# Hybrid encoder step on eight cores: the first loads reordered, and the prefix normalisation and first weight splits placed at other units

### What does this kernel compute?

```python
n = rmsnorm(h, L['g_mix'])
g_a, g_b, g_c = split(sigmoid(n @ w_in[:, 0:OFF_SC]), 3)
s_b, s_c, s_h = split(n @ w_in[:, OFF_SC:OFF_Z], 3)          # mixer A
u, new_sc = causal_dwconv(s_c * s_h, st_sc, L['sc_conv_w'])
y_a = (s_b * u) @ L['w_sc_out']
z = n @ w_in[:, OFF_Z:OFF_XBC]                               # mixer B
xbc = silu(causal_dwconv(n @ w_in[:, OFF_XBC:OFF_DT], ...))  # x, B, C
dt = softplus(n @ w_in[:, OFF_DT:OFF_CF] + dt_bias)
ys, new_ssm = ssd_scan(xs, dt, a, bm, cm, st_ssm)
y_b = (rmsnorm per group of ys * silu(z)) @ L['w_ssm_out']
c_a, c_g = split(n @ w_in[:, OFF_CF:N_IN], 2)                # mixer C
v, new_cf = causal_dwconv(c_a * sigmoid(c_g), st_cf, ...)    # 31 taps
y_c = silu(layernorm(v)) @ L['w_cf_out']
h = h + (g_a * y_a + g_b * y_b + g_c * y_c) @ L['w_o']
# then ConvFFN, per-layer inputs, final rmsnorm
```

### What does the change do?

Tile 0 is fetched in two halves, each behind a half of x, and TensorE waits for the second half of the tile only before its second half of products. The blocks of xp follow tiles 3, 7, 11 and 15 in place of 4, 8, 12 and 16, the constants follow tile 10 in place of 7, and the large table is issued by ScalarE once the second half of x has landed. The steps of the prefix rows move: squares one unit earlier; mean after unit 20 (was 21); root after 22 (was 23); scaling after units 22, 23, 25, 26, 28, 29, 31, 32 (was 24 to 31); low part after units 25, 26, 28, 29, 31, 32, 34, 35 (was 25 to 32). The splits of the weights of units 44 and 45 follow units 39 and 40 (was 42 and 43).

```diff
     for k in range(KD):
-        place(6 + 4 * (k // 2), k % 2, ("p_sq", k))
-    place(21, 0, ("p_mean",))
-    place(23, 0, ("p_rstd",))
+        place(5 + 4 * (k // 2), k % 2, ("p_sq", k))
+    place(20, 0, ("p_mean",))
+    place(22, 0, ("p_rstd",))
     for k in range(KD):
-        place(24, k, ("p_n", k))
-        place(25, k, ("p_lo", k))
-    place(U_PRE - 2, 0, ("split", U_PRE))
-    place(U_PRE - 1, 0, ("split", U_PRE + 1))
+        place(25 + 3 * k // 2, 0, ("p_lo", k))
+    for k in range(KD):
+        place(22 + 3 * k // 2, 0, ("p_n", k))
+    place(U_PRE - 5, 0, ("split", U_PRE))
+    place(U_PRE - 4, 0, ("split", U_PRE + 1))
...
-            half = KD * T // 2
+            half, wh = KD * T // 2, KD * P // 2
             for b in range(2):
                 sp.dma_start(h_res[:, b * half:(b + 1) * half], A["xw"][:, b * half:(b + 1) * half]).then_inc(S(f"x_in{b}"), 16)
+                sp.dma_start(w_raw[0][:, b * wh:(b + 1) * wh], A["w"][0, :, b * wh:(b + 1) * wh]).then_inc(S("w_in0" if b else "w_first"), 16)
             for q, (n, i, nk, k0) in enumerate(TILES):
+                if q == 0:
+                    continue
...
-                if q in (4, 8, 12, 16):
-                    b = q // 4 - 1
+                if q in (3, 7, 11, 15):
+                    b = q // 4
...
-                if q == 7:
+                if q == 10:
                     sp.dma_start(cst[:, :], A["cst"]).then_inc(S("cst_in"), 16)
...
-                    pe.wait_ge(S(f"w_in{q % NR}"), 16 * (q // NR + 1))
+                    if q == 0:
+                        pe.wait_ge(S("w_first"), 16)
+                    else:
+                        pe.wait_ge(S(f"w_in{q % NR}"), 16 * (q // NR + 1))
                     for kk in range(nk):
                         k = k0 + kk
+                        if q == 0 and kk == nk // 2:
+                            pe.wait_ge(S("w_in0"), 16)
...
             load(tab[:, 0:KD], A["tab"][:, 0:KD], "g_in")
-            load(tab[:, KD:NTAB], A["tab"][:, KD:NTAB], "tab_in")
...
             for b in range(2):
                 act.wait_ge(S(f"x_in{b}"), 16)
+                if b:
+                    load(tab[:, KD:NTAB], A["tab"][:, KD:NTAB], "tab_in")
                 A_(sq_w[:, b * half:(b + 1) * half], h_res[:, b * half:(b + 1) * half], ACT.Square).then_inc(S("sq_w"), 1)
```

### What does the profiler show before the change?

How to read it: one execution, slowest core, us unless ns; L and a number is a source line. 1 busy time by engine, 2 the same in 40 slices (tenths; PEclk the granted TensorE clock), 3 DMA queues, 4 the chain that set the end, 5 groups by cost and what they waited for, 6 DMA issues and landing times.

```text
span 812.8 us, 14061 instructions; the slowest of 8 cores (805.1 to 812.8 us)
## 1 busy us (share of the span) xinstructions
PE 788.6 (97%) x5739; PEld 770.0 (95%) x5739; DVE 400.5 (49%) x850; ACT 252.6 (31%) x452; POOL 144.2 (18%) x240
## 2 busy tenths in 40 slices
PE   6999899999999999999999999999999999999995
PEld 5999899999999999999999997988999999999995
DVE  1433752275978787878723212254611255553124
ACT  1332333266332323232322402542600232331032
POOL 0000201012333333242201330032000022220000
PEclk7999999999999999999999868999999999999998
DMA  8997762011010101010175413555588599977762
GB/s 267 336 319 224 241 206 73 27 52 53 27 53 27 52 28 53 27 50 30 42 209 191 146 62 122 164 164 173 182 252 262 157 313 311 322 257 258 243 195 83
DMA packets 35488, 127.03 MB, mean 156 GB/s; under 512 B 4192, under 2 KB 5344, under 8 KB 34528
## 3 DMA queue, kind: packets, MB, share of 16 engines
q1 hardware_dynamic: 34848, 124.36, 48.0%
q10 hardware_dynamic: 576, 1.77, 0.9%
HBM read 122.98 MB, written 3.13 MB: 155 GB/s over the span
## 4 chain that ended last, share of the span: by engine, by line
PE 88%; DVE 4%; DMA 3%; ACT 3%; issue 1%; DVEq 0%; SPq 0%; ACTq 0%
PE PS L585 47%; PE PS L560 27%; DMA w_raw<-in_w 3%; PE PS L681 3%; PE PS L672 2%; PE PS L605 1%; DVE xp L1252 1%; DVE conv L1219 1%; PE PS L767 1%; PE PS L803 1%; PE PS L748 1%; PE PS L598 1%; ACT p_hi L851 1%; PE PS L749 1%; DVE p_lo L1258 1%
## 5 line engine op out<-in xcount | busy, mean ns | idle before, releaser
L585 PEld LDWEIGHTS PS<-nf,w_raw 128*128 128x128 f32 x1280 | 174.7, 197 | 8.3 <-issue 3.7
L585 PE MATMUL PS<-nf,w_raw 128*128 128x148 f32 (+2 forms) x1280 | 179.0, 301 | 3.6 <-ACT sg L880 2.5
L560 PE MATMUL PS<-p_hi,w_hi 128*128 128x348 f32 x504 | 111.4, 329 | 2.5 <-ACT pre L957 2.5
L560 PE MATMUL PS<-p_hi,w_lo 128*128 128x348 f32 x504 | 107.9, 322 | 0.0
L560 PE MATMUL PS<-p_lo,w_hi 128*128 128x348 f32 x504 | 107.6, 322 | 0.0
L585 PE MATMUL PS<-gh,w_raw 128*128 128x148 f32 x832 | 106.4, 289 | 1.1 <-DMA w_raw<-in_w 1.1
L585 PEld LDWEIGHTS PS<-gh,w_raw 128*128 128x128 f32 x832 | 105.3, 190 | 1.4 <-DVE fb L1320 1.3
L1084 POOL COPY pre<-tab 128x3 f32<-128x3 f32 x24 | 73.3, 3057 | 174.2 <-DVE conv L1219 127.9
L1219 DVE SCALAR_TENSOR_TENSOR conv<-pre,tab,conv 128x522 f32<-128x522 f32 (+1 forms) x132 | 86.9, 720 | 6.7 <-ACT conv L959 5.7
L560 PEld LDWEIGHTS PS<-p_hi,w_hi 128*128 128x128 f32 x504 | 84.4, 190 | 2.8 <-ACT pre L957 2.7
L560 PEld LDWEIGHTS PS<-p_lo,w_hi 128*128 128x128 f32 x504 | 85.4, 189 | 0.0
(11 more groups left out here) (240 smaller groups left out, 881.7 us busy)
## 6 DMA issues: line engine op xcount, KB each, us to landing
w_raw<-in_w SPq DMA_DIRECT2D x213, 512.0 KB, 4.7
xp<-in_xp SPq DMA_DIRECT2D x4, 1044.0 KB, 12.6
w_raw<-in_w SPq DMA_DIRECT2D x8, 384.0 KB, 4.2
h_str<-in_hs ACTq DMA_DIRECT2D x1, 1024.0 KB, 7.7
w_raw<-in_w SPq DMA_DIRECT2D x8, 128.0 KB, 2.2
out_ssm<-h_str SPq DMA_DIRECT2D x1, 1024.0 KB, 9.8
out_ssm<-h_win SPq DMA_DIRECT2D x1, 1024.0 KB, 14.7
h_res<-in_xw SPq DMA_DIRECT2D x2, 352.0 KB, 4.8
```

The source lines that it names most:

```text
L560: last = pe.matmul(slot_p(n)[:, c, :], w, chunk(t, k, W, c * WC, (c + 1) * WC), start=k == 0 and z == 0, stop=k == KD - 1 and z == 2)
L585: last = pe.matmul(slot(n), w_raw[q % NR][:, kk * P:(kk + 1) * P], operand(n, k), start=k == 0, stop=k == nk_all - 1)
```

### What were the times without the change?

| | |
|---|---|
| Runs | 838.64 us median of 3 (812.65 to 840.54) |
| Profiled execution | 814.61 us; span of its slowest core 812.8 us |
| Spans of the cores | 805.1 to 812.8 us, granted clock 0.971 to 0.980 |
| Busy | PE 788.6 us (97%), DVE 400.5 us (49%), ACT 252.6 us (31%), POOL 144.2 us (18%) |
| Chain that ended last | PE 88%, DVE 4%, DMA 3%, ACT 3%, issue 1% |
| DMA busy share, 5 to 60 us | 0.96 to 1.03 in every stretch read; 319 to 348 GB/s from 10 us on |
| Granted clock (1.00 is 2.4 GHz) | 10 to 15 us 0.50, 20 to 100 us 1.00, 121 to 126 us 0.77 |
| Issue to landing | half of x (352 KB) 4.8 us; the tables (549 KB) 10.2 us |

### Did it help?

Run time went down by 1.6%.

The changed kernel takes 0.9843 of the time before (95% interval 0.981 to 0.9876). Its median over four executions is 814.40 us (800.72 to 928.64) against 839.59 us (812.65 to 841.5) before. The profiled execution took 800.72 us, against 814.61 us.

What follows compares the result with a forecast made beforehand. TensorE, busy for 97% of the span, was taken as the bound, so only gaps could change: 6 us at the start, 3 us at evictions and 3.5 us at the first split product, 12.5 us off 814.6 us: 802 us, range 795 to 811 us.

Steps and rivals of the forecast that it cites:

- The start: Before and in unit 0: with half a tile first, unit 0 ends near 11 us instead of 17.4 us, 6 us gained.
- The evictions of the mixer A units: In the prefix blocks' normalisation: evictions queue 3.3 us behind long steps; spreading these over 14 units saves 3 us.
- The first split product: At unit 44: its 2.51 us wait ended with w_lo; earlier splits remove the gap and most slow clock, 3.5 us.
- Nothing after it seems to give it back: Behind the three gaps: TensorE waits for almost nothing there, so the 12.5 us saved should stay.
- The way to slower: Up to about 60 us: busy transfers can't follow, ScalarE stands behind a late xp block, gaps outgrow the start's gain: 818 us.

### Why was the prediction right in its sum and wrong in a step and in its range?

The main cause of the measured gain: three gaps of TensorE (at the start, behind the evictions of the mixer A units, and at the first product of unit 44, the first with split weights) closed or shrank, and little was given back. In the mean of the cores' spans, 809.2 us before and 797.3 us after, moving the prefix steps gives 3.4 us alone, moving the splits 3.3 us alone, both 7.4 us, and the new loads 4.5 us on top of both: 11.9 us. The profiled executions took 814.6 us before and 800.7 us after; the ratio over the executions is 0.9843 (0.981 to 0.9876).

- **The sum** was 12.5 us off 814.6 us, so 802 us, a ratio of 0.9846; the two fastest of the four executions of the changed kernel took 800.72 and 801.79 us. Direction and size were right, the closeness in part by luck: the start brought 5.4 us in the mean where 6 us were counted, and 1.9 us of new waits for weights were counted at nothing. Against that the rest of the span, behind the first split product, came out 1.6 us shorter, where the change moves nothing; 1.0 us of it is less lost to the clock between 420 and 540 us.
- **The range, 795 to 811 us, was wrong** against the median of 814.40 us. The failing step is its base: the 12.5 us were taken off the 814.6 us of one profiled execution, and the range drawn around that, while the median before was 838.64 us over three executions and 839.59 us over four, 25 us above the base. The median after holds executions of 827.01 and 928.64 us beside 800.72 and 801.79 us. The 25.2 us between the medians are not what the change is worth; the ratio of 0.9843 and the 11.9 us are.
- **The start, "6 us, later tiles have slack": the first half nearly right, the second wrong.** Units 1 to 3 begin 5.4 us earlier (12.9 against 18.4 us in the mean). But the row it rested on, 48 matmuls without a gap, says only that tiles 1 to 3 came in time. New waits of 1.9 us in the mean appeared between 14 and 70 us, where before there were none. From 15 to 60 us the DMA engines of every core are busy for 0.99 to 1.00 of the time, at 329 to 332 GB/s (327 to 334 GB/s before). The Trainium skill, DMA: Bandwidth & Descriptors, section "Where 436 GB/s comes from", puts the limit of HBM for each core at about 358 GB/s, half of what a stack gives; the traces agree over the whole stretch, though single stretches of 5 us reached 366 GB/s. With the blocks of the prefix rows fetched where they were before, these waits did not go (2.4 us) but came before other units, and the mean span was 2.0 us longer; a later start (tile 0 fetched whole) shrank them to 0.4 us. What is won at the front is partly paid back to the same stream.
- **What made the start early** was named too narrowly. The prediction counted the bytes ahead of the first product and noted the lower clock without a price of its own. With tile 0 fetched whole, the idle stretch on the slowest core was 3.32 us, the clock fell to 0.50 and unit 0 took 5.06 us, against 1.75 + 1.46 us in halves. The halves are worth 2.8 us of the kernel; of the 3.2 us by which units 1 to 3 begin earlier with them, 1.9 us are the clock's. On one of the eight cores of the changed kernel the clock fell all the same, behind a wait of 2.06 us.
- **The evictions of the mixer A units, held up behind long steps of the normalisation (sg and ya_op), 3 us:** right. These waits and the smaller ones beside them came to 3.6 us on the slowest core before and 3.1 us in the mean; with the steps of the prefix rows moved alone none is left between 73 and 115 us, and the mean span fell by 3.4 us.
- **The first split product, 3.5 us:** right, 3.3 us with the splits moved alone, ratio 0.9957 (0.9942 to 0.9971). Reading the end of the weights' low part (w_lo), and not the eviction the wait was put down to, as the releaser is borne out: the gap fell from 2.5 to 0.5 us. The clock part was put at this gap alone, and that is not where it mostly lay. (Here and below, a loss to the clock is one minus the granted clock, times the length of the stretch.) Every core of the kernel before lost 1.7 us to the clock between 60 and 140 us: two cores behind this gap, six behind the gap of 2.5 us for sg just before 100 us. Core 0 before, ahead of its first split product at 123.3 us:

```profile
95.00:100.00 5.00, 2.70 (x20) 2.25 (x18) 3.25 (x4) 1.80 (x2) 1.50 (x1) 1.00 0.87 243
100.00:105.00 5.00, 4.42 (x22) 4.42 (x22) 4.41 (x7) 1.78 (x4) 0.00 (x0) 0.66 0.28 97
```

  With the prefix steps moved alone all eight cores lost the 1.7 us at the first split product instead, with the splits moved alone four of the eight lost it behind the gap for sg, and with steps and splits moved none did.
- **"Nothing after it seems to give it back":** right behind the first split product, where the rest of the span is 1.6 us shorter in the profiled executions (808.6 - 122.7 against 796.9 - 112.6 us); wrong for the start, as said above.
- **The way to slower** that the prediction named, transfers that can't follow, so that ScalarE stands behind a late block of prefix rows (818 us), didn't come. That the transfers can't follow did show itself, as waits for weights, and cost 1.9 us.

What was not foreseen: the new loads alone were worth 0.8 us (ratio 0.999, 0.9978 to 1.0002) and 4.5 us in company of the other two parts. The traces account for most of it. Alone, the start gains 5.1 us, then 2.9 us go into waits, 1.1 us more than before are lost to the clock between 30 and 140 us (0.9 us more behind the gap at the first split product and 0.4 us more beside the waits for weights, on two cores, against 0.2 us less behind the gap for sg), and 0.5 us more between 420 and 540 us: 0.6 us is left. In company the start gains 5.5 us (18.5 to 12.9 us), 1.9 us go into waits, none to the clock between 30 and 140 us, and 1.2 us less between 420 and 540 us: 4.8 us. That is read from one execution each, the last figure from six cores of the kernel with steps and splits moved under the old loads, and a part of both balances, the clock between 420 and 540 us, lies where the change moves nothing. Why the waits came out at 2.9 us in one case and 1.9 us in the other, with the same loads, stays open, as does whether the clock's part would repeat.

### What carries over to other kernels?

Price an early gap of TensorE twice, for itself and for the clock behind it: with the first operand in halves the work began 3.2 us earlier, and 1.9 us of that were the clock's. Before counting an earlier start in full, look at how busy the transfers are right behind it; where they are saturated, part comes back as waits for weights, and reordering them here only moved the waits. And where the named releaser of a wait ended well before the engine went on, look for the producer that ended just then: here moving it removed 2 of 2.5 us.

### What did the runs show of the hardware that was not expected?

A gap of 2.5 us in an otherwise busy stream can lower TensorE's clock, and doesn't each time: after the same 2.5 us gap before the first split product, two of eight cores lost 1.7 us to the clock before the change, and all eight with the prefix steps moved alone. The length of the gap alone does not tell. Ahead of its second half of tile 0, core 3 of the changed kernel waited 2.06 us and lost 1.7 us to the clock: that half took 2.49 us. Core 2 of the changed kernel with the blocks of the prefix rows fetched where they were before waited 3.17 us there and went on at the full clock, 1.46 us for the half:

```profile
10.43 1.46 PE L594 MATMUL PS<-gx,w_raw 128*128 128x176 f32 x8 [3.17 <-DMA w_raw<-in_w]
```

The Trainium skill, TensorE: Matmul & The Clock Gate, Part 1, says that the clock has two levels and that the same kernel can measure differently by the gate's phase; the trace agrees, with 0.50 the lowest clock of a stretch.

The largest loss to the clock is elsewhere, from 420 to 540 us, where TensorE works through small products and is never idle by the profile. In the mean of the cores it is 11.7 us before and 10.7 us after, by core 8.5 to 13.7 us before. Core 0 of the kernel before, and core 0 of the changed kernel:

```profile
440.00:460.00 20.00, 20.00 (x186) 18.61 (x185) 6.22 (x6) 9.11 (x14) 8.98 (x3) 0.91 0.50 164
460.00:480.00 20.00, 20.00 (x165) 19.82 (x164) 3.10 (x5) 2.86 (x3) 2.18 (x1) 0.67 0.21 67
480.00:500.00 20.00, 20.00 (x89) 15.25 (x88) 4.07 (x2) 4.15 (x13) 5.26 (x2) 0.82 0.40 131
500.00:520.00 20.00, 20.00 (x181) 19.68 (x182) 4.58 (x2) 8.78 (x17) 1.90 (x1) 0.91 0.41 133
```

```profile
440.00:460.00 20.00, 20.00 (x185) 18.79 (x185) 1.75 (x4) 6.41 (x7) 4.43 (x2) 0.86 0.44 133
460.00:480.00 20.00, 20.00 (x90) 16.88 (x90) 6.23 (x4) 2.23 (x7) 7.44 (x2) 0.67 0.24 79
480.00:500.00 20.00, 20.00 (x165) 17.30 (x165) 2.29 (x1) 8.50 (x16) 1.90 (x1) 0.96 0.40 132
500.00:520.00 20.00, 20.00 (x151) 17.77 (x150) 8.28 (x8) 10.28 (x17) 5.25 (x4) 1.00 0.61 183
```

That is 20 x (0.09 + 0.33 + 0.18 + 0.09) = 13.8 us before and 20 x (0.14 + 0.33 + 0.04) = 10.2 us after, in a stretch that the change doesn't touch. Such differences scatter the cores' spans by some us, and a single execution of a small change should be read with that in mind.
